# The second-matrix loads of an expert loop move to ScalarE's own queue

## The edit

SyncE's loops cover only slots 0 to 7. ScalarE issues the loads of slots 8 to 11 at the end of its step, after the copy into `y`; the last step, which has no next expert, is taken out of the loop. The very first expert's loads and the rest of SyncE's program stay. The counts that SyncE waits for stay too.

```diff
-            for j in range(SLOTS):
+            for j in range(W1_SLOTS):
                 sp.wait_ge(slots_free, j + 1)
                 load_slot(j, 2 if j < EARLY else 1)
-            for j in range(EARLY, SLOTS):
+            for j in range(EARLY, W1_SLOTS):
                 sp.wait_ge(slots_free, SLOTS + j + 1)
                 load_slot(j, 2)
             with sp.Fori(2, NE - 1) as e:
-                for j in range(SLOTS):
+                for j in range(W1_SLOTS):
                     sp.wait_ge(slots_free, e * SLOTS + j + 1)
                     load_slot(j, e + 1)
...
             n = act.value_load(n_steps[0:1, 0:1], min_val=NE, max_val=STEPS)
-            with act.Fori(0, n) as i:
+            more = act.value_load(n_steps[0:1, 1:2], min_val=0, max_val=STEPS - NE)
+
+            def act_step(i):
                 act.wait_ge(gmin_ready, i + 1)
                 act.activation(sig[:], gmin[:], ACT.Sigmoid, scale=ALPHA).then_inc(sig_ready, 1)
...
                 act.wait_ge(slots_free, (i + 1) * SLOTS)
                 act.activation(y[:], bank[2][:], ACT.Copy).then_inc(y_ready, 1)
 
+            def load_second(e):
+
+                for j in range(W1_SLOTS, SLOTS):
+                    m = j - W1_SLOTS
+                    src = a["w2"][0][bass.ds(e, 1)][:, 2 * m * P:(2 * m + 2) * P, :].rearrange(
+                        "e (q p) n -> p (e q) n", p=P)
+                    act.dma_start(ring[:, j, :].rearrange("p (q n) -> p q n", q=2), src).then_inc(slot_in[j], 16)
+
+            with act.Fori(0, NE - 1) as i:
+                act_step(i)
+                load_second(i + 1)
+            with act.If(more > 0):
+                with act.Fori(0, more) as i:
+                    act_step(i + (NE - 1))
+                    load_second(i % NE)
+            act_step(n - 1)
```

## What the kernel has to compute

```python
for e in range(N_EXPERTS):                      # 32
    hdn = xt @ w1[e] + b1[e]                    # w1[e] 1024 x 2048, float32
    gate = jnp.minimum(hdn[:, :D_FF_EXPERT], SWIGLU_LIMIT)
    up = jnp.clip(hdn[:, D_FF_EXPERT:], -SWIGLU_LIMIT, SWIGLU_LIMIT)
    act = (up + 1.0) * gate * jax.nn.sigmoid(SWIGLU_ALPHA * gate)
    out = out + combine[:, e:e + 1] * (act @ w2[e] + b2[e])   # w2[e] 1024 x 1024
```

## Baseline

| | us |
|---|---|
| time, median of 3 runs (lowest, highest) | 1138.17 (1135.16, 1138.92) |
| span of the profiled execution | 1136.2 |
| TensorE matmuls busy | 1052.5 (93%) |
| VectorE busy | 396.0 (35%) |
| ScalarE busy | 191.4 (17%) |
| loads of expert weights, issue to landing, median | 20.6 |

### Its profile

One profiled execution on the slowest core, in us unless ns is written; L12 is line 12 of the kernel. 1 busy time (PEld: TensorE's weight loads), 2 busy tenths in 40 slices (PEclk: granted clock), 3 DMA queues, 4 the chain that ended last, 5 costly groups with the idle time before them and its releaser, 6 DMA issues.

```text
span 1136.2 us, 16919 instructions
## 1 busy us (share of the span) xinstructions
PE 1052.5 (93%) x6393; PEld 436.0 (38%) x6393; DVE 396.0 (35%) x878; ACT 191.4 (17%) x305; POOL 26.2 (2%) x22
## 2 busy tenths in 40 slices
PE   9999899999999999999999999999999999999996
PEld 8874443333333333333332333333333333333332
DVE  5963743333333333332222223333332233332226
ACT  2740511111111111111011111111111001110134
POOL 1400300000000000000000000000000000000000
PEclk9999999999999999999999999999999999999998
DMA  9934488999999999999999999999999999999951
GB/s 308 364 122 155 176 338 343 420 418 417 418 416 419 416 418 417 418 417 417 417 418 418 419 419 418 419 417 418 417 419 417 418 416 418 417 418 416 418 213 38
DMA packets 83415, 426.23 MB, mean 375 GB/s; under 512 B 9028, under 2 KB 9868, under 8 KB 50600
## 3 DMA queue, kind: packets, MB, share of 16 engines
q1 hardware_dynamic: 83400, 426.03, 92.7%
HBM read 424.57 MB, written 1.43 MB: 375 GB/s over the span
## 4 chain that ended last, share of the span: by engine, by line
PE 36%; DMA 27%; SPq 19%; DVE 12%; issue 4%; ACT 2%; DVEq 0%
DMA ring<-in_w 26%; PE bank L1502 13%; SPq L389 12%; PE bank L1536 11%; SPq L394 7%; DVE h L1059 4%; PE bank L1229 3%; PE bank L1313 3%; DVE expert_pick L850 1%; PE bank L1578 1%; DVE gu L1106 1%; DVE uclip L1103 1%; PE bank L1587 1%; PE bank L1520 1%; DVE xgT L1022 1%
## 5 line engine op out<-in xcount | busy, mean ns | idle before, releaser
L1502 PE MATMUL bank<-ring,xgT 128*64 128x512 f32 x2024 | 454.3, 595 | 28.3 <-DMA ring<-in_w 28.3
L1502 PEld LDWEIGHTS bank<-ring,xgT 128*64 128x64 f32 x2024 | 139.5, 136 | 325.4 <-issue 226.3
L1536 PE MATMUL bank<-ring,actT 128*64 128x512 f32 x1024 | 226.8, 595 | 10.1 <-ACT actT L680 10.1
L1101 DVE TENSOR_SCALAR gmin<-bank 128x512 f32<-128x512 f32 x32 | 22.1, 691 | 366.4 <-PE bank L1502 366.4
L1536 PEld LDWEIGHTS bank<-ring,actT 128*64 128x64 f32 x1024 | 70.7, 137 | 140.9 <-issue 127.9
L1095 DVE TENSOR_SCALAR wpick<-slot_no,pos,share 128x128 f32<-128x128 f32 (+1 forms) x96 | 27.1, 338 | 277.1 <-PE bank L1502 277.1
L678 ACT ACTIVATE sig<-gmin 128x512 f32<-128x512 f32 x32 | 20.1, 630 | 431.3 <-DVE gmin L1101 431.3
L1059 DVE TENSOR_TENSOR h<-bank,h 128x512 f32<-128x512 f32 x132 | 84.8, 684 | 10.3 <-PE bank L1452 9.2
L1440 PEld LDWEIGHTS bank<-pick,x_parts 128*128 128x128 bf16 x1584 | 57.0, 98 | 27.7 <-issue 27.7
L1452 PE MATMUL bank<-y,wpickT 64*128 64x512 f32 x264 | 65.6, 615 | 0.8 <-ACT y L684 0.8
L1440 PE MATMUL bank<-pick,x_parts 128*128 128x64 bf16 x1584 | 60.9, 194 | 2.7 <-DVE xs_parts L1034 2.7
(11 more groups left out here) (286 smaller groups left out, 622.1 us busy)
## 6 DMA issues: line engine op xcount, KB each, us to landing
ring<-in_w SPq DMA_DIRECT2D x381, 1024.0 KB, 20.6
ring<-in_w_in SPq DMA_DIRECT2D x3, 2048.0 KB, 13.6
ring<-in_w_out SPq DMA_DIRECT2D x1, 4096.0 KB, 16.7
ring<-in_w_pg SPq DMA_DIRECT2D x4, 1024.0 KB, 19.4
ring<-in_w_in SPq DMA_DIRECT2D x2, 1024.0 KB, 7.9
h<-in_x_prompt SPq DMA_DIRECT2D x2, 512.0 KB, 3.8
ring<-in_w_pp SPq DMA_DIRECT2D x1, 1024.0 KB, 4.9
early_x<-in_w SPq DMA_DIRECT2D x1, 1024.0 KB, 4.7
```

Of the source, the lines that this page charges most:

```text
L1502: ins = pe.matmul(bank[part][r, :], xgT[:, k, :], w[:, c:c + HALF], start=False, stop=(k == W1_SLOTS - 1), skip_group_check=True)
L1536: ins = pe.matmul(bank[2][CAP * m:CAP * (m + 1), :], actT[:, half:half + CAP], ring[:, W1_SLOTS + j, c:c + HALF], start=(f == 0), stop=(f ...
```

## Forecast, written ahead of the run

Transfers were taken to bound the kernel: a period of 32.5 instead of 30.1 us, less 0.5 us back, gave +1.9 us in 30 steps, +57 us, about 1195 us. It predicted 1190 us, range 1138 to 1225; slower 0.77.

## Timing with the edit

Run time went up by 2.8%.

The changed kernel took 1170.47 us (median of 4 runs, 1169.43 to 1172.87) beside 1138.45 us: a ratio of 1.0282, 95% interval 1.0262 to 1.0303, slower. The profiled execution has a span of 1167.7 us, 31.5 us more than before.

The account below looks back on a forecast made before the run.

Parts of the forecast that it names:

- The transfers bound the kernel: Through the expert steps, transfers run at 418 GB/s without a hole; one expert's twelve loads, 12.58 MB, take 30.1 us.
- the 2.5 of the prediction: TensorE's waits for ring loads: beyond an ordinary gap of 0.29 us a pause, about 2.5 us a step are real.
- The issue on ScalarE itself costs little: After the copy into y, ScalarE has nothing else due until the sigmoid at 623, so issuing w2 loads costs little.
- Row by row the four loads take 30.1 us: Queues alternating by row give w2 a third of the rate: four loads take 30.1 us, period 32.5 instead of 30.1.
- 1.9 us in each of 30 steps: Net loss per expert step from late w2 loads: +1.9 us in 30 steps, +57 us.
- what the prediction took back, 0.5 us: Until the first w1 slot is freed, w2 runs alone; this was taken as 0.5 us back.
- No slowdown but for a hole in the first steps: Rival: queues share by bytes, w2 takes 20.1 us, period stays 30.1: 1138 us, up to 1150; within 0.3%: 0.13.
- the sum: Over 30 expert steps, +1.9 us each gives +57 us, about 1195 us for the whole kernel.

## Looking back

### Why the prediction was right, and which term was too large

The main cause, about 22 of the 32 us: two queues that alternate packet by packet, one with packets of 8 KB (the first matrix, w1) and one of 4 KB (the second, w2), so that w2, now issued as one late batch, gets a third of the rate and at times lands too late. While both queues had work they moved 381 and 375 packets, 2.73 and 1.47 MB. With w2 in rows of 8 KB, everything else of the change kept, they moved 289 and 290 packets and 2.11 MB each, and the kernel took 1140.66 us instead of 1170.47. The kernel before, with the same longer rows, took 1130.90 us; so with equal rows the change costs 9.8 us. The Trainium skill, "DMA: Bandwidth & Descriptors", section "Queues, rings and completion order", says that each DMA engine takes turns between its queues a packet at a time; the packet counts agree with it, with what the trace counts as a packet, here one row of a load.

Point by point:

- *The transfers bound the kernel, at 418 GB/s and 30.1 us an expert.* Right. Before, 263.17 MB moved between 430 and 1060 us, and steps are 30.12 us apart; raising the rate to 422 GB/s by longer rows on the one queue gave 1130.90 us. But it holds for the later steps only: the first ten copies into `y` of the kernel before are 28.17 us apart, and of TensorE's 85 waits for w1 in the stretch 300 to 1060 us all but one lie behind 430. By that, TensorE's slack is 1.95 us a step and not the 2.5 of the prediction.
- *The issue on ScalarE itself costs little.* Right. Four issues take 1.99 us, and the sigmoid behind them still waits 10.3 us for VectorE. With the own queue filled slot by slot the kernel took 1144.96 us.
- *Row by row the four loads take 30.1 us, and the period becomes 32.5 us in every step.* The sharing was right, and so was what follows from it; the size, 1.9 us in each of 30 steps, was not. From a late step to a late step (copies into `y` at 543.54 and 1004.64, 15 steps) the mean is 30.74 us, 0.62 more than 30.12. The term that was too small is what the prediction took back, 0.5 us, for the time that w2 runs alone until the first w1 slot is freed. Once the transfers had run dry, w2 had the engines nearly to itself for 5 us: from 668 to 673 us its queue moved 481 of 484 packets, 1.90 of a batch's 4.19 MB. The lead that this gives is used up only over the next steps. The issue to landing of the four w2 loads of five batches in a row, from the one behind 543.54 to the one behind 666.43:

```profile
DMA to landing us min/median/max: 5.1/12.0/22.0
...
DMA to landing us min/median/max: 6.4/16.7/26.7
...
DMA to landing us min/median/max: 6.0/15.1/25.2
...
DMA to landing us min/median/max: 9.1/19.1/29.2
...
DMA to landing us min/median/max: 4.9/11.4/21.5
```

The last load of a batch landed 22.0, 26.7, 25.2, 29.2 and 21.5 us after its issue. TensorE is ready for the slot of that load some 24.7 us after the issue (in the fourth of these batches the matmuls of the first three w2 slots were done at 658.16, and the last load was issued at 633.47), so two of the five were a little late and only the fourth badly. The late steps are the long ones, 34.7 us in the case shown.

- *No slowdown but for a hole in the first steps, up to 1150 us, if the queues share by bytes.* This did not happen, but with equal rows the price was indeed of that kind: 9.8 us between the one queue and the late own queue, both with 8 KB rows. 5.3 of them are a hole in the first steps: between 150 and 235 us 30.63 instead of 32.85 MB moved, at 422 GB/s.

What the sum left out, as worked out from the traffic: the transfers stood still 24.3 us longer than before between 150 and 1060 us. 10.1 of these lie ahead of 300 us, where the lead over TensorE is built up: before, the first ten copies into `y` follow each other at 28.17 us, after, only the first three. 14.2 lie in the later steps. The remaining 7 us of the 31.5 are not in this count; 1.4 of them arise ahead of the first expert's copy, with a granted clock of 0.89 instead of 1.00 in the first 30 us, and the rest I did not isolate. Step by step, as the copies into `y` show it: the changed kernel falls 25.4 us further behind in the first 12 steps (copies at 174.31 and 543.54, before at 172.87 and 516.69) and 9.3 in the next 15, and gains 4.3 in the last four. Its own mean step is 30.77 us in the 12 and 30.74 in the 15, so it loses no more per step at first; but the kernel before takes only 28.17 us for nine of the 12. The sum, with a period of 30.1 before and 32.0 after in 30 steps, put the first too long in these nine and the second too long throughout. The two errors partly cancel; that 1195 came as near as it did to 1170.47 is in part luck.

Neither half of the change does it alone: late issue on one queue took 1144.40 us, the own queue with early issue 1144.96 us, beside 1139.47 us for the kernel before on that chip. On one queue a late w2 is still served before the next w1. On an own queue that is filled slot by slot, a third against two thirds is just what a step needs. Only the late batch of 4 KB rows beside 8 KB rows falls behind by tens of us.

A second price came with the long waits. From the changed kernel's table of stretches (length, busy time of PE, PEld, DVE, ACT, POOL, granted clock, DMA share, GB/s):

```profile
600.80:603.00 2.20, 2.15 (x12) 0.86 (x14) 0.00 (x0) 0.17 (x1) 0.00 (x0) 1.00 1.00 417
...
662.00:664.00 2.00, 1.29 (x4) 0.53 (x6) 0.00 (x0) 0.00 (x0) 0.00 (x0) 0.50 1.03 426
664.00:667.00 3.00, 3.00 (x10) 0.82 (x8) 0.00 (x0) 0.57 (x1) 0.00 (x0) 0.50 0.61 251
```

After a wait of 2.08 us the granted clock at 600.80 is 1.00, and the last eight matmuls of w2 take 1.94 us. After the wait of 4.55 us it is 0.50 at 662, the lower of its two levels (1.2 instead of 2.4 GHz), and the same eight take 3.68 us. The copy into `y`, and with it the next issue, comes 1.74 us later; that is a large part of the 2 us in which the transfers stand still. Seven steps show the 3.68 us, 12.2 us of TensorE's time in all. This is worked out from rows; no run took the clock's part away by itself, so how much of the 32 us it makes up is not shown.

### What to carry to other kernels

When transfers are the bound, one queue in the order of use is also a schedule: what is needed next is served next. Splitting it over two queues hands the order to an alternation by packet, so compare row lengths on the two sides before splitting, and keep both queues filled early. An issue put behind a consumer's last use can be harmless on one queue and expensive on another.

### What the hardware showed that I had not expected

- Rows of 8 KB instead of 4 KB for a third of the bytes raise the rate from 418 to 422 GB/s and saved 8.6 us of this kernel (1130.90 us beside 1139.47, ratio 0.9926).
- SyncE's issue of a 1,024 KB load takes 0.33 us when its queue has room, as everywhere in the changed kernel between 300 and 1060 us, and up to 4.4 us with the one backlogged queue of before; the loads themselves kept the transfers at 418 GB/s there, so no cost of it is seen.
